# Seven block products for eight in layer 0's channel mixer, and eight small projections moved into a layer norm

## The edit

The gate, the up and the down products of layer 0 go over to Strassen's identity (the form with 7 products and shared sums). A unit takes two output chunks at once. Its weights are 2 x 2 blocks (two outputs by an even and an odd input chunk), its activations 2 x 2 blocks (even and odd input chunk by the two halves of the tokens). Where 8 block products stood there are now 7, of sums and differences: P1 to P7, each of one call per pair of input chunks. With 4 pairs a unit has 28 calls for 32. For the hidden layer the two outputs are the gate and the up chunk of one f; for the gate and the down products they are two neighbouring chunks. There are 38 units (`UNITS`): 4 gate, then up 8, down 4, up 6, down 4, up 8, down 4. The down products now run over three groups of hidden chunks, 8, 6 and 8, so the second has 3 pairs.

PE writes three banks per unit, and two sets of three take turns. The order is P1, P6, P2, P7, P5, P4, P3: A holds P1 and then P1 + P2, B holds P6, then + P7, then + P4, C holds P5, then + P3. Between two additions to one bank ACT (P1) or DVE (P6, P7, P5) reads it, and PE waits for that (`act_read`, `drained`). In the first down unit of a group P2 stands ahead of the last call of P6.

DVE gets new work: four sums of weights per unit, one unit ahead (`tile_sums`, 512 columns each); the sums of x (`token_sums`) and of the hidden chunks (`hidden_sums`); five to seven drains of 272 columns per unit, beside wider ones (`drain_unit`). `prep(1, 0)` is now a generator of single steps: `ticks(k)` runs k of them at set places of a unit.

The projections have their own weights (`proj_w_in`, loaded by POOL into free ends of the ring's slots) and the fourth pair of banks: projection 0 ahead of PE's sum of `rst`, 1 behind it, 2 to 4 behind the sum of squares, 5 to 7 inside the first gate unit. "bt" and "kd" become `aux`, behind four later units. POOL writes the zeros only once the first up unit is done.

```diff
+                def projection(m):
...
+                    for h in range(2):
+                        for kc in range(2):
+                            last = mm(p[:, 512 * h:512 * h + HT], w[:, 128 * kc:128 * kc + 128], pt[:, kc, HT * h:HT * h + HT],
+                                      start=(kc == 0), stop=(kc == 1))
+                    last.then_inc(aux_filled, 1)
...
+                    def part(name, o, w, rhs, js, start=False, note=False):
+                        for j in js:
...
+                            last = mm(o, w(j), rhs(j), start=(start and j == 0), stop=(j == np_ - 1), skip_group_check=True)
...
-                            if l == 0:
-                                V.memset(m8x[:, 0:1], 0.0).then_inc(hid_ready, 1)
...
+                    part("P1", A_, lambda j: w1[:, j, 0, :], x11, every, start=True, note=True)
+                    if v == 0:
+                        projection(5)
...
+                    second = lambda js: part("P6", B_, lambda j: sum2[:, j, :], lambda j: T2[:, j, :], js, start=True)
...
+                    pe.wait_ge(act_read, READ_AT[v, "P1"])
+                    part("P2", A_, lambda j: w1[:, j, 1, :], x21, every)
+                    if v == 0:
+                        projection(6)
+                        pe.wait_ge(sum_step, 4 * v + 2)
+                        second(every)
+                        projection(7)
...
+                    pe.wait_ge(sum_step, 4 * v + 4)
+                    pe.wait_ge(drained, DRAIN_AT[v, "P6"])
+                    part("P7", B_, lambda j: w2[:, j, 0, :], t3, every, note=True)
...
+                    part("P5", C_, lambda j: sum1[:, j, :], lambda j: T1[:, j, :], every, start=True)
+                    pe.wait_ge(drained, DRAIN_AT[v, "P7"])
+                    part("P4", B_, lambda j: w2[:, j, 1, :], lambda j: T4[:, j, :], every)
+                    pe.wait_ge(drained, DRAIN_AT[v, "P5"])
+                    part("P3", C_, lambda j: sum4[:, j, :], x22, every)
...
+                    V.tensor_tensor(sum1, w2[:, :, 0, :], w2[:, :, 1, :], ALU.add).then_inc(sum_step, 1)
...
+                    V.tensor_tensor(sum2, sum1, w1[:, :, 0, :], ALU.subtract).then_inc(sum_step, 1)
...
+                    V.tensor_tensor(w2[:, :, 0, :], w1[:, :, 0, :], w2[:, :, 0, :], ALU.subtract).then_inc(sum_step, 1)
...
+                    V.tensor_tensor(sum4, w1[:, :, 1, :], sum2, ALU.subtract).then_inc(sum_step, 1)
...
+                    dve.wait_ge(turn_step, 4)
+                    dve.wait_ge(aux_filled, 8)
+                    V.tensor_tensor(T4[:, :], o_[:, :, 0:HT], T2[:, :], ALU.subtract).then_inc(turn_step, 1)
...
+                        out(V.tensor_tensor(hi, hi, Y_, ALU.add))
+                        ticks(3)
...
+                        done("P3")
+                        out(V.tensor_tensor(lo[:, HT:T], lo[:, HT:T], c_, ALU.add))
...
+                        ticks(2)
+                        return
...
+                    layer_norm(1, projection)
+                    for m in (2, 3, 4):
+                        projection(m)
+                    for v, (kind, b, i) in enumerate(UNITS):
+                        unit(v, n)
+                        n += 2
...
+                        if (kind, b) == ("up", 0):
+                            if i == 0:
+                                step_exp(1, 0)
+                            if i == 3:
+                                radius(1, 0)
+                                angle(1, 0)
...
+                    pool.wait_ge(product_done, PRODUCT_AT[unit_of["up", 0, 0], "P3"])
```

More of the change, by code:

```diff
@@ L1516, in layer_norm @@
                                     ALU.subtract).then_inc(centred if kc < KC - 1 else m[0], 1)
+                if between is not None:
+                    between()
                 dve.wait_ge(rst_ready, k + 1)
@@ L1533, in cmul, with multiply, stage @@
                     link(V.tensor_tensor(o[1], t1, t2, ALU.add))
+                yield 0
+            def multiply(*args, **kw):
+                for _ in cmul(*args, **kw):
+                    pass
+            def stage(steps_of):
+                while not next(steps_of):
+                    pass
             def add_up(m, before):
@@ L1694, in _ @@
             ahead = prep(0, 0)
-            next(ahead)
-            next(ahead)
+            stage(ahead)
+            stage(ahead)
             layer_norm(0)
@@ L1707, in _ @@
                 other = prep(l, 1)
-                next(other)
-                next(other)
+                stage(other)
+                stage(other)
                 if l == 0:
@@ new lines, in _, with first_sums, ticks_of, ticks @@
+                if l == 0:
+                    n0 = JOBS[0] + WIN_T + 8 + 24
+                    def first_sums():
+                        for _ in tile_sums(0, n0):
+                            pass
+                    layer_norm(1, first_sums)
+                    token_sums()
+                    ahead = prep(1, 0)
+                    left = {"stage": 1, "over": False}
+                    def ticks_of(v):
+                        kind, b, i = UNITS[v]
+                        if v <= unit_of["up", 0, 0] or left["over"]:
+                            return lambda k: None
+                        limit = 1 if (kind, b) == ("up", 0) and i < 4 else 5
+                        def ticks(k):
+                            for _ in range(k):
+                                if left["stage"] > limit or left["over"]:
+                                    return
+                                got_ = next(ahead, 2)
+                                left["stage"] += int(got_ == 1)
+                                left["over"] = got_ == 2
+                        return ticks
+                    for v in range(len(UNITS)):
+                        following = tile_sums(v + 1, n0 + 2 * v + 2) if v + 1 < len(UNITS) else iter(())
+                        drain_unit(v, following, ticks_of(v))
+                    assert left["stage"] == 6
+                    sums_done[0] += KC - 1
+                    layer_norm(2)
+                    continue
```

501 lines of the change are left out of this document (388 added, 113 removed).

## The computation

```python
x = layer_norm(ALPHA * x + mixed, ln1_g, ln1_b)
ple = sigmoid(x @ ple_w_gate) * (p @ ple_w_proj)      # gate 1024x1024, projection 256x1024
ffn = (silu(x @ w_gate) * (x @ w_up)) @ w_down        # 1024x2816 twice, 2816x1024
x = layer_norm(ALPHA * x + ffn + ple, ln2_g, ln2_b)
```

## The kernel as it stood

| | |
|---|---|
| time of three runs | 2103.89, 2121.36, 2122.95 us; median 2121.36 |
| the profiled execution | span 2104.4 us; its own time is this span, no other figure of it is given |
| PE | busy 1946.4 us, 92% of the span |
| DVE, ACT, POOL | busy 708.7, 385.8, 229.7 us: 34%, 18%, 11% |
| TensorE's mean granted clock | 0.957 of full |
| chain that ended last | PE 76%, DVE 10%, ACT 4% of the span |

### Profiler output for the unedited kernel

The page is one execution under the profiler, slowest core; times in us unless marked ns, Lnnn a source line. Parts: engine busy times, 40 slices in busy tenths (PEclk is TensorE's granted clock), DMA queues, the critical chain, the costliest instruction groups (busy, mean ns, idle before and its releaser), DMA issues.

```text
span 2104.4 us, 29840 instructions
## 1 busy us (share of the span) xinstructions
PE 1946.4 (92%) x11320; PEld 1634.8 (78%) x11322; DVE 708.7 (34%) x1872; ACT 385.8 (18%) x745; POOL 229.7 (11%) x413
## 2 busy tenths in 40 slices
PE   7999988799999999998999988699999999999974
PEld 4787654588888888886777664588999999999972
DVE  5895982410440100012764982431000000000015
ACT  5212343301100000001312343311000010001013
POOL 1223310100000132200312000020000000000110
PEclk8999999899999999999999999889999999999995
DMA  4535431512222233320435311232766877797851
GB/s 172 154 68 165 131 107 41 206 66 64 77 82 73 65 112 111 116 75 30 100 100 143 94 41 46 88 140 80 233 224 223 291 244 262 249 313 269 294 208 50
DMA packets 94493, 294.81 MB, mean 140 GB/s; under 512 B 22294, under 2 KB 23030, under 8 KB 94178
## 3 DMA queue, kind: packets, MB, share of 16 engines
q1 hardware_dynamic: 71218, 223.88, 32.1%
q0 software_dynamic: 23152, 69.17, 11.3%
HBM read 265.45 MB, written 37.77 MB: 144 GB/s over the span
## 4 chain that ended last, share of the span: by engine, by line
PE 76%; DVE 10%; ACT 4%; issue 2%; DMA 1%; POOL 0%; DVEq 0%; POOLq 0%; ACTq 0%; SPq 0%
PE pair L776 37%; PE pair L1177 25%; PE pair L986 2%; PE pair L798 2%; DVE phase L1760 1%; DVE cst L1759 1%; PE pair L954 1%; ACT phase L1360 1%; DVE phase L1818 1%; PE pair L946 1%; PE pair L1052 1%; PE pair L1169 1%; PE pair L1130 1%; DVE phase L1518 1%; PE pair L829 1%
## 5 line engine op out<-in xcount | busy, mean ns | idle before, releaser
L776 PE MATMUL pair<-x_res,ring 128*128 128x272 f32 (+2 forms) x2816 | 673.4, 400 | 23.3 <-ACT x_res L1251 12.2
L776 PEld LDWEIGHTS pair<-x_res,ring 128*128 128x128 f32 x2816 | 542.5, 194 | 147.9 <-issue 29.1
L1177 PE MATMUL pair<-phase,ring 128*128 128x136 f32 (+5 forms) x4224 | 539.6, 291 | 8.8 <-issue 7.9
L1177 PEld LDWEIGHTS pair<-phase,ring 128*128 128x128 f32 x4224 | 536.7, 191 | 11.0 <-issue 9.9
L776 PE MATMUL pair<-phase,ring 128*128 128x272 f32 x832 | 194.2, 393 | 2.0 <-DVE mark L2078 2.0
L776 PEld LDWEIGHTS pair<-phase,ring 128*128 128x128 f32 x832 | 157.8, 190 | 35.3 <-DVE mark L2078 2.9
L2110 DVE TENSOR_TENSOR phase<-sg,pair 128x136 f32<-128x136 f32 (+5 forms) x88 | 27.2, 309 | 362.9 <-ACT sg L1461 362.9
L2075 DVE TENSOR_TENSOR phase<-sg,pair 128x544 f32<-128x544 f32 x22 | 15.9, 721 | 264.3 <-PE pair L776 264.3
L1461 ACT ACTIVATE sg<-pair 128x136 f32<-128x136 f32 (+5 forms) x88 | 25.9, 294 | 327.8 <-PE pair L1177 327.8
L2113 DVE COPY phase<-pair 128x272 f32<-128x272 f32 (+5 forms) x32 | 15.0, 468 | 170.4 <-PE pair L1177 170.4
L986 PE MATMUL pair<-cat,ring 128*128 128x384 f32 (+1 forms) x256 | 65.0, 409 | 5.2 <-ACT cat L1393 3.7
(11 more groups left out here) (383 smaller groups left out, 1772.5 us busy)
## 6 DMA issues: line engine op xcount, KB each, us to landing
ring<-w_gu_t SPq DMA_DIRECT2D x220, 512.0 KB, 4.2
ring<-w_dn_t SPq DMA_DIRECT2D x80, 704.0 KB, 5.4
ring<-w_in_t SPq DMA_DIRECT2D x28, 512.0 KB, 4.3
phase<-page_stage POOLq DMA_DIRECT2D x6, 2048.0 KB, 12.3
ring<-w_out_t SPq DMA_DIRECT2D x48, 256.0 KB, 2.6
ring<-w_ple_t SPq DMA_DIRECT2D x16, 640.0 KB, 6.3
gathered_x<-q POOLq DMA_DIRECT2D x9, 512.0 KB, 10.8
rbias<-f_scratch POOLq DMA_DIRECT2D x2, 2048.0 KB, 10.1
```

Of the source, the lines that this page charges most:

```text
L776: last = mm(pair[s][0:rows, 512 * half:512 * half + b - a], w(kc), rhs(kc)[:, a:b], start=(i == 0), stop=(i == len(kcs) - 1))
L1177: last = mm(pair[s][:, 512 * j:512 * j + CAPS[e]], w[:, 128 * kc:128 * kc + 128], src[:, kc, :], start=(kc == 0), stop=(kc == kn_ - 1))
```

## Measured

Change in run time: -3.1%.

The changed kernel takes 2047.78 us in the median of four runs (2045.62 to 2050.64), the kernel before 2119.78 (2103.89 to 2122.95): a ratio of 0.969, 95% interval 0.966 to 0.972. The two profiled executions, with spans of 2104.4 and 2044.4 us, lie 60.0 us apart, the medians 72. The forecast was 2048 us, 65 less than the mean of before's executions.

What follows compares the result with a forecast made beforehand. PE alone was taken to bound the mixer, at 0.2292 us per matmul instruction. Gains of 62 us in gate and mixer and 3 in the first layer norm, 65 together, against a mean of 2113 gave 2048 us, range 2030 to 2080.

Steps and rivals of the forecast that it cites:

- First unit 23.3 us, P7 at 16.0: First gate unit: P7 waits for DVE's T4 and P6's drain until 16.0 us; four runs follow, 23.3 us in all.
- (a): First down unit of each group: P7 follows P6's last call directly, so its drain is uncovered, 3 x 0.77 = 2.3 us.
- (b): Group 0's second and third down units: DVE's long preparation steps make drains 2.7 and 6.8 us late, together 9.5.
- (c): Fifth up unit: ACT's small functions and loads stand before the copy of P1, making P2 1.0 us late.
- tail 1.7: From PE's last matmul of the mixer to the second layer norm's first: 1.7 us, for 1.9 before.
- Tables 8.7: Layer 1's tables, now behind four units, cost PE the same 1.91 + 6.74 = 8.7 us.
- Sum 512 us: Gate's first matmul to second layer norm's first: terms of 508.6 plus 3.4 for one clock fall, 512 for 574.2 before.
- First layer norm, 3 us: Projections fill idle time there and zeros come later: 3 us gained, between 3.6 gained and 2 lost.
- Base 2113: Mean of the four executions of the kernel before, two near 2104 and two near 2122, from which the gain was subtracted.
- One handoff per unit exposed: Rival: one of each unit's reads between additions to a bank is uncovered, 29 us, giving 2077; chance 8%.
- full exposure: Rival: all three reads between additions to a bank uncovered in all 38 units, 88 us, giving 2136; chance 5%.
- The clock did not swing from unit to unit: Clock rival: short waits lower TensorE's clock repeatedly, 19 falls of 3.4 us eat the gain, giving 2113; chance 4%.

Runs made afterwards that it cites:

- the second trace: The changed kernel, and likewise the kernel before, profiled once more with nothing changed: 2045.78 us and 2115.20 us.
- best_2: Second trace of spread plus two edits (long steps' pairs cut into single instructions, projection 7 of the first gate unit before P6): 2036.99 us.
- best_more: The kernel of best_2 with DVE's fourth weight sum of 37 units done four times over: 2040.10 us.
- exposed: Changed kernel with P6 directly before P7 in all units, so DVE's read of P6's bank is uncovered: 2107.64 us.
- spread: Changed kernel with DVE's long preparation steps one or two at a time behind a unit's last drain, over six units: 2035.34 us.
- lnback: Changed kernel with the first six projections moved out of the first layer norm into the first gate unit, behind P1: 2055.97 us.

## Afterwards

### Why the prediction was right, and where its terms were off

- **PE alone sets the time; 0.2292 us an instruction.** Held: 2072 instructions, no idle time in ordinary units, clock 1.00.
- **First unit 23.3 us, P7 at 16.0.** 23.45 and 16.05, where the clock holds; the second trace has 24.85, by the fall in P1, for which the prediction had no term. Runs best_2 and best_more show what the place of projection 7 cost: P7 at 14.77 with it moved.
- **(a) 0.77 at each first down unit.** 0.58 us of idle at each; the unit is 0.82 longer (13.65 us for 12.83), and the run exposed has 0.84 for the same handoffs. The 0.77 lacked the slower start behind a wait.
- **(b) 2.7 and 6.8 us, and one fall of the clock, 3.4.** 2.5, 6.6 and 3.0; shown by the run spread, which got 10.6 us back. That there is one fall was luck: in the second trace there are two.
- **(c) 1.0 us behind ACT's functions; tail 1.7.** 0.9 (P2 at 526.64 against 525.72) and 1.58.
- **Tables 8.7.** Mis-sized: the units that carry them are 9.3 us longer.
- **Sum 512 us.** 511.98 and 513.59. The agreement to 0.1 is luck: (b) with its fall came out 0.7 below its terms, the tables 0.6 above, and the clock moves single executions by 1 to 2 us here.
- **First layer norm, 3 us.** 3.1 and 5.1. The sum hides a mis-sized term: projection 0 was taken as 0.6 us late (1.83 behind a wait of 1.26), it is 1.1, as it starts 0.41 late itself. The share of the zeros' place was argued then and is shown now.
- **Base 2113.** This step was weakest: the prediction said that no row explained executions near 2104 and near 2122. The runs show that the difference goes with the granted clock: of thirteen later executions of before the four at a mean clock of 0.959 to 0.961 took 2104.8 to 2107.3 us, the five at 0.951 to 0.954 took 2116.6 to 2119.5. The second trace shows some of the falls, around both layer norms and in layer 1. So 2048 against 2047.78 rests on a mean of four executions that happened to fit; the profiled pair alone gave 60 us, the medians 72. The 72 are likely too many: three later sets of before, 31 executions, have medians of 2110.33, 2111.70 and 2107.20 us, and against these 2047.78 is 59 to 64 less, though not measured beside them.
- **Rivals.** One handoff per unit exposed was priced at 29 us and full exposure at 88; the run that exposes two in 32 units cost 55, so the prices were nearly right and the place was covered. The clock did not swing from unit to unit; short waits did bring it down in the first unit of four traces, at 1.1 to 3.1 us. Loads were not waited for in the mixer.

### What to carry to other kernels

Where PE has no idle time, an identity that takes an eighth of its products gives nearly an eighth of their time. The 148 calls less are worth 67.8 us at 0.2292 us an instruction. Of the 62 us of the stretch 9.2 belong to the five projections that only moved into the layer norm, so some 53 are the identity's with DVE's long steps in its way, and some 66 in run best_2 (574.2 - 498.6 - 9.2). The condition is that each addition into a bank that another engine reads first has one other run of PE before it: 0.84 us per handoff decides, not the 192 us that DVE works more (282.9 us in the stretch for 91.2). Look for the longest row of steps between two drains, not for the busy share: 71 us more of DVE cost nothing in the stretch, a dozen steps in the wrong place cost 10.6. Idle PE time ahead of a stage is worth filling for the clock as well, though it is no guarantee: in the first products of the gate the clock was down in all three traces that left the 6.12 us empty (the kernel before twice, and run lnback), and in four of the nine that filled it.

### What the runs showed of the hardware

- Behind a wait of about 2 us TensorE's clock falls in one execution and not in another: layer 1's 64 transposes ran partly at 1.2 GHz behind waits of 1.71, 2.15 and 2.50 us (12.22, 12.94 and 10.76 us), and at 2.4 GHz behind 2.38 and 2.45 (6.72). A longer wait is not the worse one. In the mixer it stood behind 2.38 us in one execution of the changed kernel and fell behind 2.37 in the other. Behind the wait of 6.4 us it fell in both; behind waits of 0.6 us, twice in each ordinary unit of the run exposed, it did not; behind waits of 0.6 to 0.7 us between pairs of instructions, in the first unit, it fell in four traces of nine.
- One such fall costs up to 6 us (12.94 for 6.72), more than most of the edits tried here, so two kernels that differ by less are compared by the stretch that differs.
